# Moving state stores and row spreads from the GpSimd queue to the SyncE and ScalarE queues in a two-layer decoder step

## The chip, the cores and the metric

The kernel runs on one core of one Trainium2 chip. The metric is the device time of one launch in microseconds (us). "Before" is the kernel as it stood, timed in 3 runs.

## The reference, cut to what matters

One inference step of a two-layer decoder trunk in float32. 256 prompt tokens and 8 sampled sequences of 8 tokens (T = 320 tokens in all) go through each layer. A layer has two parallel branches that carry matrix states, HGRN2 (8 heads, 128x128 state) and mLSTM (4 heads, 256x256 state), a gated merge, and a feed-forward part: dense in layer 0, eight experts in layer 1.

```
def token_mixer(x, s_hgrn, c_m, n_m, m_m, conv_buf, ...):
    z = x @ w_in
    ...
    o_a, s_new = hgrn2_scan(q_a, key_a, log_f, v_a, s_hgrn.astype(f32))
    o_a = rms_norm_heads(o_a, ...) * jax.nn.silu(ag.astype(f32)).reshape(...)
    y_a = o_a.reshape(bsz, seq, A_WIDTH_V).astype(x.dtype) @ w_pa
    ...
    h_b, c_new, n_new, m_new = mlstm_scan(q_b, k_b, v_b, i_pre, log_fg, c_m.astype(f32), ...)
    ...
    y_b = h_b.reshape(bsz, seq, B_WIDTH).astype(x.dtype) @ w_pb
    merged = jax.nn.sigmoid(ga) * y_a + jax.nn.sigmoid(gb) * y_b
    out = merged @ w_o
```

In each scan the state is updated once per chunk, `s_new = exp(g_last) * s + k^T v` for HGRN2 and `C_new = decay * C + k^T (w v)` for mLSTM. For the 8 sampled sequences the whole chunk is their 8 tokens, so every state is read from memory once, used, updated once and written back once. The updated states are outputs (`hgrn_sample`, `c_sample`): per layer 4 MB of HGRN2 and 8 MB of mLSTM state.

## The kernel before, in words

All five engines run programs written out by hand, and they meet only through semaphores. Weights and sampled states of a layer's mixer come in units of 1 MB, in the order of the list `MIXER`, through a ring of four SBUF slots (`RING = 4`, `ring`). The load of unit i (`mixer_load`, L2360 to L2370, on the SyncE queue SP) waits until unit i-4, which lay in the same slot, is done with. For a weight unit that is a matmul of TensorE. For a state unit it is the landing of its store, since the updated state lies in the slot until it has been written to memory.

The units around the change are, in order: S0, bv, S1, bv, S2, bv, S3, bv (two sequences of HGRN2 state each, and the value weights of the mLSTM branch), C0 to C7 (one sequence of mLSTM state each), then the four units of `w_pa`. So S2 takes the slot of S0, C4 to C7 take those of C0 to C3, and the four `w_pa` units take those of C4 to C7.

A weight unit is split before TensorE uses it: ScalarE copies it to a rounded "high" part (`unit_high`, L1141, 1.9 us) and VectorE subtracts to a "rest" (`unit_rest`, L1617, 2.3 us). TensorE then does three matmuls for each product. A projection writes one of two PSUM banks (pool "G"), which is freed when its result has been copied out.

The sampled states. `hgrn_states` on TensorE (L667 to L692) reads a unit S for the output of the old state (L676) and then makes k^T v of its two sequences (L690). VectorE adds that to the decayed state in place (L2009). `sampled_mlstm` does the same for the C units (L837 and L851; VectorE L2154), two sequences at a time. VectorE puts the HGRN2 normalisation of two heads (`hgrn_norm`, L2136 to L2141) between two pairs. The matmuls of k^T v need the rows of each sequence on partitions 0, 32, 64 or 96. These are made by `spread`: eight small copies, SBUF to SBUF, 8 rows x 4 KB each, for each of `kA`, `vA`, `kB` and `vB`.

What GpSimd's queue (POOL) does before the change in a layer, in this order: memsets and the spaced-out queries `qzA`; `spread` of kA and vA once ScalarE has evacuated the last prompt state (`st`); the store of each S unit when VectorE has updated it; `spread` of kB and vB; the queries `qzB`; the store of each C unit when VectorE has updated it. Each store has a semaphore of its own (`stored`), and the load that takes the slot waits for it on SP.

ScalarE at the two places of the change: after the copy of `st` (L1402) it rounds the gate weights (L1410), which VectorE and then TensorE's `gates` wait for, and goes on evacuating projections. In the head loop of the mLSTM branch (L1461 on) it copies the prompt state of each head (L1480), and after the loop squares the HGRN2 outputs (L1486), on which TensorE's `head_sums` "rms" waits.

Of the kernel before, what the change touches and what calls it, by code (L numbers as in the profile page):

```python
# [10 lines left out]
DB, DS = 8, 8  # L11
# [4 lines left out]
HA = 8  # L16
HB = 4
# [17 lines left out]
RING = 4  # L35
# [81 lines left out]
MIXER = mixer_units()  # L117
# [70 lines left out]
def build(nc, I, O, table):  # L188
    ctx = ExitStack()
    with ctx:  # L190
# [92 lines left out]
        kA = view(a_x + 2 * H, 4, T)  # L283
# [3 lines left out]
        kTok = view(a_kt, 3, D)  # L287
# [831 lines left out]
        def _(act):  # L1119
# [239 lines left out]
            for l in range(DEPTH):  # L1359
# [6 lines left out]
                for hf in range(2):  # L1366
# [38 lines left out]
                    if hf == 0:  # L1405
                        while todo:
                            step()
                act.wait_ge(*dv_s.at("qS", l, 1))
                act.wait_ge(load["gates"], 16 * (l + 1))
                nc.scalar.activation(gwh, gw, ACT.Copy).then_inc(*ac_s.done("gates high", l))  # L1410
                step()
# [49 lines left out]
                for h in range(HB + 1):  # L1461
                    if h < HB:
                        act.wait_ge(*pe_s.at("spread", l, h, 1))
                        if h >= 2:
                            act.wait_ge(*dv_s.at("nS", l, h - 2))
                        elif l > 0:
                            act.wait_ge(*dv_s.at("nS", l - 1, HB - 1))
                        nc.scalar.activation(eb[h % 2], of(l, "spread", h, 1)[:, 0:T + NS + DB], ACT.Copy)\
                            .then_inc(*free(ac_s, l, "spread", h, 1))
                        table[("act", "eb", l, h)] = ac_s.count  # L1470
                        act.wait_ge(*dv_s.at("w", l, h))
                        nc.scalar.activation(wW[h % 2][:, 0:384], wW[h % 2][:, 0:384], ACT.Exp, scale=-1.0)\
                            .then_inc(*ac_s.done())
                        nc.scalar.activation(wW[h % 2][0:NS, 384:448], wW[h % 2][0:NS, 384:448], ACT.Exp, scale=-1.0)\
                            .then_inc(*ac_s.done("ew", l, h))
                    if h > 0:
                        act.wait_ge(*pe_s.at("cP", l, h - 1))
                        if l * HB + h > 1:
                            act.wait_ge(stored["cp"], 16 * (l * HB + h - 1))
                        nc.scalar.activation(cP, of(l, "cP", h - 1).rearrange("p (c v) -> p c v", c=2), ACT.Copy)\  # L1480
                            .then_inc(*free(ac_s, l, "cP", h - 1))
                        table[("act", "cPo", l, h - 1)] = ac_s.count

                act.wait_ge(*dv_s.at("oS", l))
                act.wait_ge(*dv_s.at("nS", l, HB - 1))
# [773 lines left out]

        @block.gpsimd  # L2260
        def _(pool):
            def spread(name, dst, rows_, l):

                for b in range(DB):
                    g = slice(32 * (b % 4), 32 * (b % 4) + DS)
                    pool.dma_start(dst[g, b // 4, :], rows_[DS * b:DS * b + DS, 2, :]).then_inc(spread_rows[name], 16)

            nc.gpsimd.memset(ident, 0.0).then_inc(*po_s.done())
            nc.gpsimd.memset(ones, 1.0).then_inc(*po_s.done())
            nc.gpsimd.memset(eps, EPS).then_inc(*po_s.done())  # L2270
# [10 lines left out]
            for l in range(DEPTH):  # L2281
                if l > 0:
                    pool.wait_ge(*ac_s.at("ln2", l - 1, KC - 1))
                for t in (Qe[0], Qe[1], Ke[0], Ke[1]):
                    nc.gpsimd.memset(t, 0.0).then_inc(*po_s.done())
                for hf in range(2):
                    if hf == 1:
                        pool.wait_ge(*ac_s.at("exp end", l, 0))
                    nc.gpsimd.memset(R, 0.0).then_inc(*po_s.done("R", l, hf))
                    if hf == 0:  # L2290

                        pool.wait_ge(*dv_s.at("qS", l, 0))
                        pool.wait_ge(*ac_s.at("scT"))
                        nc.gpsimd.memset(U[:, :, 0:UP], 0.0).then_inc(*po_s.done())
                        nc.gpsimd.tensor_copy(U[:, :, UP + SEQ:].rearrange("p c (b u) -> p c b u", b=DB)[:, :, :, 0:UP],
                                              scT[:, :, 24 * l:24 * l + 24].rearrange("p c (b r) -> p c b r", b=DB))\
                            .then_inc(*po_s.done("U", l))

                pool.wait_ge(*ac_s.at("kt", l, 1, 2))
                for i in range(2):  # L2300
                    nc.gpsimd.memset(qzA[i][:, 0:D], 0.0).then_inc(*po_s.done())
                pool.wait_ge(*po_s.last())
                pool.wait_ge(*dv_s.at("qS", l, 1))
                for i in range(2):
                    nc.gpsimd.tensor_copy(apart(qzA[i]), qS[:, :, 32 * i:32 * i + 32].rearrange("p h (b t) -> p b h t", b=4))\
                        .then_inc(*po_s.done("qzA", l))
                pool.wait_ge(*ac_s.at("st", l, 1))
                spread("kA", kA4, kTok, l)
                spread("vA", vA4, vTok, l)
                for u in range(DB // 2):  # L2310
                    pool.wait_ge(*dv_s.at("newS", l, 2 * u + 1))
                    pool.dma_start(O["hgrn_sample"][l, 2 * u:2 * u + 2].rearrange("b h k v -> k b h v"),
                                   unit_at(l, "S", u)[0].rearrange("p (b h v) -> p b h v", b=2, h=HA))\
                        .then_inc(stored[f"S{u}"], 16)
                pool.wait_ge(*dv_s.at("ktB", l, HB - 1, 2))
                spread("kB", kB4, kTB, l)
                spread("vB", vB4, vB, l)
                pool.wait_ge(*pe_s.at("nn", l, HB - 1))
                pool.wait_ge(spread_rows["kB"], 16 * DB * (l + 1))
                for i in range(2):  # L2320
                    nc.gpsimd.memset(qzB[i][:, 0:D], 0.0).then_inc(*po_s.done())
                    pool.wait_ge(*po_s.last())
                    nc.gpsimd.tensor_copy(apart(qzB[i]), qI[:, :, 32 * i:32 * i + 32].rearrange("p h (b t) -> p b h t", b=4))\
                        .then_inc(*po_s.done("qzB", l, i))
                for b in range(DB):
                    pool.wait_ge(*dv_s.at("newC", l, b))
                    pool.dma_start(O["c_sample"][l, b].rearrange("h (c k) v -> k h c v", c=2),
                                   unit_at(l, "C", b)[0].rearrange("p (h c v) -> p h c v", h=HB, c=2))\
                        .then_inc(stored[f"C{b}"], 16)

            pool.wait_ge(*pe_s.at("unit", 1, "wo", 1, 1))
            pool.wait_ge(*pe_s.at("var1", 1))
# [7 lines left out]
        def _(sp):  # L2340
# [19 lines left out]
            def mixer_load(l, i):  # L2360
# [7 lines left out]
                    sp.wait_ge(*dense_done(last_dense(i)))  # L2368
                u = MIXER[i]
                sp.dma_start(unit_dst(l, *u), unit_src(l, *u)).then_inc(unit_at(l, *u)[1], 16)  # L2370

            def experts(ps, first):

# [49 lines left out]
            for l in range(DEPTH):  # L2423
# [9 lines left out]
                for i in range(NMIXER):  # L2433
# [5 lines left out]
                        store_prompt(l, 1)  # L2439
                    if MIXER[i] == ("C", RING, 0):  # L2440
                        store_heads(l)
                    mixer_load(l, i)
                sp.wait_ge(*ac_s.at("nro", l))
                sp.dma_start(O["n_sample"][l].rearrange("b h (c d) -> (b h c) d", c=2), nrow).then_inc(stored["n"], 16)
# [79 lines left out]
```

## Time and profile before

| | |
|---|---|
| median of 3 runs | 2455.45 us (2452.58 to 2456.4) |
| the profiled execution, its own time | 2452.58 us |
| its span in the trace | 2450.8 us |
| mean granted TensorE clock | 0.941 of full speed |
| TensorE busy | 2249.1 us (92%) |
| VectorE busy | 1592.4 us (65%) |
| ScalarE busy | 1156.2 us (47%) |
| GpSimd busy | 87.7 us (4%) |
| DMA queue of SP, ScalarE | 53.0% of 16 engines, 443.88 MB |
| DMA queue of GpSimd (software_dynamic) | 3.8% of 16 engines, 27.27 MB |

The profile is one execution. Busy time of an engine excludes the time in which it issues DMAs. Where the text speaks of "issue to landing", that is from the start of the DMA instruction on its queue to the arrival of its last byte as the semaphore tells it. The 27.27 MB on GpSimd's queue are the 24 state stores of 1 MB and the 64 spread copies of 32 KB.

The parts of the span: layer 0's mixer 0 to about 610 us with the HGRN2 states at 260 to 317 us and the mLSTM states at 395 to 446 us; its dense feed-forward to about 915; layer 1's mixer to about 1560, with the same two stages some 901 us after those of layer 0; the experts to the end.

### The profile page before, as it was taken

What the parts mean: (1) busy time and instruction counts of PE and PEld (TensorE: products, weight loads), DVE (VectorE), ACT (ScalarE), POOL (GpSimd) and SP (SyncE); (2) the same over time, 40 slices, a digit from 0 to 9 for tenths busy, and PEclk for the clock granted to TensorE, in tenths of its full rate; (3) what the DMA queues carried; (4) which work ended last, traced back from release to release, by engine and by line L of the source; (5) the groups of instructions that cost most, each with busy time, mean ns of one, the idle gap of its engine ahead of it and who ended that gap; (6) DMA issues with size and microseconds to landing.
All of it is one profiled execution on the core that took longest, in us unless ns stands there. A gap on an engine that the chain in (4) does not pass through costs nothing.

```text
span 2450.8 us, 31442 instructions
## 1 busy us (share of the span) xinstructions
PE 2249.1 (92%) x13220; PEld 1966.3 (80%) x13220; DVE 1592.4 (65%) x1806; ACT 1156.2 (47%) x1156; POOL 87.7 (4%) x139
## 2 busy tenths in 40 slices
PE   7889998799799998989897899799999999999996
PEld 6788765689699987878674899778888888888884
DVE  5745756655544435664757555478898988989893
ACT  4443331244343335353321343366676766767673
POOL 1001002000000000001011000000000000000000
PEclk9999997799899998999895899899999999999998
DMA  5223534634344432223516444388999999999990
GB/s 166 69 90 95 160 97 137 221 107 155 121 138 138 147 113 86 69 91 103 188 58 209 155 136 137 132 323 321 359 336 325 366 320 351 343 325 362 325 326 23
DMA packets 288141, 473.24 MB, mean 193 GB/s; under 512 B 16618, under 2 KB 158202, under 8 KB 287992
## 3 DMA queue, kind: packets, MB, share of 16 engines
q1 hardware_dynamic: 279324, 443.88, 53.0%
q0 software_dynamic: 8576, 27.27, 3.8%
q8 instruction: 107, 1.75, 0.3%
q14 instruction: 42, 0.34, 0.0%
q10 hardware_dynamic: 92, 0.00, 0.0%
HBM read 439.10 MB, written 29.92 MB: 191 GB/s over the span
## 4 chain that ended last, share of the span: by engine, by line
PE 75%; DVE 11%; ACT 4%; issue 1%; DMA 1%; SPq 0%; DVEq 0%; ACTq 0%
PE bank L528 11%; PE bank L530 11%; PE bank L529 10%; PE bank L534 10%; PE bank L535 10%; PE bank L536 10%; PE bank L901 2%; PE bank L877 2%; DVE arena L2136 1%; PE bank L623 1%; ACT mixer_high L1141 1%; PE bank L851 1%; DVE mixer_rest L1617 1%; PE bank L713 1%; PE bank L740 1%
## 5 line engine op out<-in xcount | busy, mean ns | idle before, releaser
L1771 DVE TENSOR_TENSOR unit_rest<-weights,unit_high 128x2048 fp32r<-128x2048 f32 x198 | 452.1, 2290 | 85.8 <-ACT unit_high L1264 84.9
L1264 ACT ACTIVATE unit_high<-weights 128x2048 fp32r<-128x2048 f32 x198 | 379.3, 1919 | 159.5 <-PE bank L530 154.2
L1617 DVE TENSOR_TENSOR mixer_rest<-weights,mixer_high 128x2048 fp32r<-128x2048 f32 x96 | 219.5, 2288 | 216.6 <-ACT mixer_high L1141 216.5
L534 PE MATMUL bank<-tokens_in_high,mixer_high 128*128 128x320 f32 x896 | 285.3, 318 | 8.2 <-DVE tokens_in_rest L2253 6.4
L528 PE MATMUL bank<-unit_high,tokens_high 128*128 128x512 f32 (+1 forms) x768 | 290.5, 378 | 2.0 <-DVE tokens_rest L1777 2.0
L530 PE MATMUL bank<-unit_high,tokens_rest 128*128 128x512 f32 (+1 forms) x768 | 286.6, 373 | 0.0
L529 PE MATMUL bank<-unit_rest,tokens_high 128*128 128x512 f32 (+1 forms) x768 | 286.2, 373 | 0.0
L535 PE MATMUL bank<-tokens_in_rest,mixer_high 128*128 128x320 f32 x896 | 280.6, 313 | 0.0
L536 PE MATMUL bank<-tokens_in_high,mixer_rest 128*128 128x320 f32 x896 | 280.0, 312 | 0.0
L1141 ACT ACTIVATE mixer_high<-weights 128x2048 fp32r<-128x2048 f32 x96 | 182.9, 1907 | 136.4 <-PE bank L536 58.2
L534 PEld LDWEIGHTS bank<-tokens_in_high,mixer_high 128*128 128x128 f32 x896 | 173.3, 193 | 9.6 <-DVE tokens_in_rest L2253 6.9
L535 PEld LDWEIGHTS bank<-tokens_in_rest,mixer_high 128*128 128x128 f32 x896 | 172.0, 192 | 0.4
L536 PEld LDWEIGHTS bank<-tokens_in_high,mixer_rest 128*128 128x128 f32 x896 | 171.3, 191 | 0.0
L1771 DVE TENSOR_TENSOR unit_rest<-arena,unit_high 128x2048 fp32r<-128x2048 f32 x66 | 150.9, 2290 | 28.8 <-ACT unit_high L1264 28.7
L530 PEld LDWEIGHTS bank<-unit_high,tokens_rest 128*128 128x128 f32 x768 | 145.0, 189 | 25.9
L528 PEld LDWEIGHTS bank<-unit_high,tokens_high 128*128 128x128 f32 x768 | 145.1, 189 | 25.3 <-DVE tokens_rest L1777 2.1
L529 PEld LDWEIGHTS bank<-unit_rest,tokens_high 128*128 128x128 f32 x768 | 145.1, 189 | 23.5
L1264 ACT ACTIVATE unit_high<-arena 128x2048 fp32r<-128x2048 f32 x66 | 126.6, 1920 | 52.3 <-PE bank L530 52.3
L528 PE MATMUL bank<-unit_high,hidden_high 128*128 128x512 f32 x352 | 137.1, 390 | 1.1 <-DVE hidden_rest L1795 1.1
L530 PE MATMUL bank<-unit_high,hidden_rest 128*128 128x512 f32 x352 | 137.1, 389 | 0.0
L529 PE MATMUL bank<-unit_rest,hidden_high 128*128 128x512 f32 x352 | 137.0, 389 | 0.0
L1123 ACT ACTIVATE arena<-bank 128x320 f32<-128x320 f32 (+2 forms) x72 | 35.2, 490 | 213.0 <-PE bank L536 132.5
(401 smaller groups left out, 4427.9 us busy)
## 6 DMA issues: line engine op xcount, KB each, us to landing
weights<-in_w_in SPq DMA_DIRECT2D x72, 1024.0 KB, 5.2
weights<-in_w_ex_gate SPq DMA_DIRECT2D x67, 1024.0 KB, 6.8
weights<-in_w_ex_up SPq DMA_DIRECT2D x66, 1024.0 KB, 6.5
weights<-in_w_ex_down SPq DMA_DIRECT2D x65, 1024.0 KB, 6.9
arena<-in_w_ex_down SPq DMA_DIRECT2D x23, 1024.0 KB, 6.8
arena<-in_w_ex_up SPq DMA_DIRECT2D x22, 1024.0 KB, 7.0
arena<-in_w_ex_gate SPq DMA_DIRECT2D x21, 1024.0 KB, 7.0
weights<-in_state_mlstm_c SPq DMA_DIRECT2D x16, 1024.0 KB, 6.7
```

Of the source, the lines that this page charges most:

```text
L528: nc.tensor.matmul(out, xh, wh, start=start, stop=False)
L529: nc.tensor.matmul(out, xh, wl, start=False, stop=False)
L530: return nc.tensor.matmul(out, xl, wh, start=False, stop=stop)
L534: nc.tensor.matmul(out, wh, xh, start=start, stop=False)
L535: nc.tensor.matmul(out, wh, xl, start=False, stop=False)
L536: return nc.tensor.matmul(out, wl, xh, start=False, stop=stop)
L877: mm = nc.tensor.matmul(out[:, 0:T], ones, src[:, k, :], start=k == 0, stop=k == KC - 1)
L901: nc.tensor.matmul(bank[5 + k // 4][:, chunk(k % 4)], xtk[:, t, chunk(k)], selm[x % 2][:, t, :], start=t == 0, stop=t == 2)
L1141: nc.scalar.activation(split_at_home(l, *u)[0], place_, ACT.Copy).then_inc(*ac_s.done("unit high", l, *u))
L1264: nc.scalar.activation(high[n % MOE_SPLIT], raw[n % MOE_RAW], ACT.Copy).then_inc(mo_high, 1)
L1617: nc.vector.tensor_tensor(wl, unit_at(l, *u)[0], wh, ALU.subtract).then_inc(*dv_s.done("unit rest", l, *u))
L1771: nc.vector.tensor_tensor(rest[n % MOE_SPLIT], raw[n % MOE_RAW], high[n % MOE_SPLIT], ALU.subtract)\
```

## The change

Three edits. The kA and vA spreads go to ScalarE's queue, after the copy of the last prompt state and ahead of the rounding of the gate weights. The kB and vB spreads go to ScalarE's queue too, in the last pass of the head loop, after a wait for VectorE's last key rows. The state stores go to SP's queue: each stands directly ahead of the load that takes its slot, which waits for its landing. GpSimd keeps its memsets and the spaced-out queries.

```
@@ scalar
                 act.wait_ge(*dv_s.at("qS", l, 1))
+                for b in range(DB):
+                    g = slice(32 * (b % 4), 32 * (b % 4) + DS)
+                    act.dma_start(kA4[g, b // 4, :], kTok[DS * b:DS * b + DS, 2, :]).then_inc(spread_rows["kA"], 16)
+                    act.dma_start(vA4[g, b // 4, :], vTok[DS * b:DS * b + DS, 2, :]).then_inc(spread_rows["vA"], 16)
                 act.wait_ge(load["gates"], 16 * (l + 1))
...
+                    if h == HB - 1:
+                        act.wait_ge(*dv_s.at("ktB", l, h, 2))
+                        for b in range(DB):
+                            g = slice(32 * (b % 4), 32 * (b % 4) + DS)
+                            act.dma_start(kB4[g, b // 4, :], kTB[DS * b:DS * b + DS, 2, :]).then_inc(spread_rows["kB"], 16)
+                            act.dma_start(vB4[g, b // 4, :], vB[DS * b:DS * b + DS, 2, :]).then_inc(spread_rows["vB"], 16)
@@ gpsimd
-                pool.wait_ge(*ac_s.at("st", l, 1))
-                spread("kA", kA4, kTok, l)
-                spread("vA", vA4, vTok, l)
-                for u in range(DB // 2):
-                    pool.wait_ge(*dv_s.at("newS", l, 2 * u + 1))
-                    pool.dma_start(O["hgrn_sample"][l, 2 * u:2 * u + 2]..., unit_at(l, "S", u)[0]...)
-                        .then_inc(stored[f"S{u}"], 16)
-                pool.wait_ge(*dv_s.at("ktB", l, HB - 1, 2))
-                spread("kB", kB4, kTB, l)
-                spread("vB", vB4, vB, l)
...
-                for b in range(DB):
-                    pool.wait_ge(*dv_s.at("newC", l, b))
-                    pool.dma_start(O["c_sample"][l, b]..., unit_at(l, "C", b)[0]...).then_inc(stored[f"C{b}"], 16)
@@ sync
+            def store_states(l, name, i):
+                out = O["hgrn_sample"][l, 2 * i:2 * i + 2].rearrange("b h k v -> k b h v") if name == "S" else \
+                    O["c_sample"][l, i].rearrange("h (c k) v -> k h c v", c=2)
+                last = 2 * i + 1 if name == "S" else i
+                sp.wait_ge(*dv_s.at("newS" if name == "S" else "newC", l, last))
+                sp.dma_start(out, unit_dst(l, name, i, 0)).then_inc(stored[f"{name}{i}"], 16)
...
+                    if i >= RING and MIXER[i - RING][0] in ("S", "C"):
+                        store_states(l, *MIXER[i - RING][0:2])
                     mixer_load(l, i)
```

SP's queue before, in layer 0, from the loads of S2 to those of `w_pa` (`stored_C0` is the landing of the store of C0, which GpSimd issues):

```order
L2370 DMA weights<-in_state_mlstm_c 128x8x256 [waits stored_C0]
L2370 DMA weights<-in_state_mlstm_c 128x8x256 [waits stored_C1]
L2370 DMA weights<-in_state_mlstm_c 128x8x256 [waits stored_C2]
L2370 DMA weights<-in_state_mlstm_c 128x8x256 [waits stored_C3]
L2370 DMA weights<-in_w_pa 128x8x256 [waits stored_C4]
```

The same place after the change, where L2365 is the store and L2358 the load:

```order
L2365 DMA out_c_sample<-weights 128x8x256 [waits vector_steps]
L2358 DMA weights<-in_state_mlstm_c 128x8x256 [waits stored_C0]
L2365 DMA out_c_sample<-weights 128x8x256 [waits vector_steps]
L2358 DMA weights<-in_state_mlstm_c 128x8x256 [waits stored_C1]
L2365 DMA out_c_sample<-weights 128x8x256 [waits vector_steps]
L2358 DMA weights<-in_state_mlstm_c 128x8x256 [waits stored_C2]
```

A store now stands behind the load that waited for the store before it. Before, GpSimd issued both stores of a pair one after the other, whatever SP waited for. The pattern goes on to C7 and the fourth `w_pa` unit. The four S stores stand in the same way ahead of the loads of S2, S3, C0 and C2.

ScalarE's queue at the first place, from the last evacuation of key rows; before:

```order
L1141 ACTIVATE mixer_high_58<-weights 128x2048 [waits tensor_steps,ring_full3]
L1402 ACTIVATE arena<-bank 128x512 [waits stored_st,tensor_steps]
L1410 ACTIVATE gates_high<-arena 128x64
```

and the difference with the change there, of whose sixteen DMAs the first four stand here:

```order
 L1402 ACTIVATE arena<-bank 128x512
-L1410 ACTIVATE gates_high<-arena 128x64
+L1411 DMA arena<-arena 8x1024
+L1412 DMA arena<-arena 8x1024
+L1411 DMA arena<-arena 8x1024
+L1412 DMA arena<-arena 8x1024
```

After the sixteen, ScalarE comes to the gate weights (now L1414) and to the next projection's evacuation.

## Rows read from the trace of the kernel before

**Rows 1.** The page: busy time (us, share, instructions), and the chain by engine.
```profile
PE 2249.1 (92%) x13220; PEld 1966.3 (80%) x13220; DVE 1592.4 (65%) x1806; ACT 1156.2 (47%) x1156; POOL 87.7 (4%) x139
...
PE 75%; DVE 11%; ACT 4%; issue 1%; DMA 1%; SPq 0%; DVEq 0%; ACTq 0%
```
**Rows 2.** Timeline, SP, 276 to 280 and 408 to 428 us: start, duration, instruction.
```profile
277.86 0.70 SPq L2370 DMA_DIRECT2D weights<-in_state_hgrn  x1
278.60 2.02 SPq L2370 DMA_DIRECT2D weights<-in_w_in  x1
...
409.63 0.38 SPq L2370 DMA_DIRECT2D weights<-in_state_mlstm_c  x1
413.33 0.38 SPq L2370 DMA_DIRECT2D weights<-in_state_mlstm_c  x1
...
426.66 0.37 SPq L2370 DMA_DIRECT2D weights<-in_state_mlstm_c  x1
```
**Rows 3.** Timeline, POOL, 150 to 620 us; in brackets idle before and releaser.
```profile
233.57 8.36 POOL L2266 DMA_DIRECT2D arena<-arena  x16 [6.42 <-ACT gates_high L1410]
271.37 1.20 POOL L2312 DMA_DIRECT2D out_hgrn_sample<-weights  x1 [29.44 <-DVE weights L2009]
...
378.20 8.21 POOL L2266 DMA_DIRECT2D arena<-arena  x16 [60.89 <-DVE arena L2094]
...
404.25 1.82 POOL L2327 DMA_DIRECT2D out_c_sample<-weights  x2 [15.08 <-DVE weights L2154]
```
**Rows 4.** Issue to landing (last column, median us), issues at 271.37, 306.45 and 404.25.
```profile
out_hgrn_sample<-weights POOLq DMA_DIRECT2D x1, 1024.0 KB, 6.4
...
weights<-in_state_mlstm_c SPq DMA_DIRECT2D x1, 1024.0 KB, 5.7
...
out_c_sample<-weights POOLq DMA_DIRECT2D x1, 1024.0 KB, 5.4
```
**Rows 5.** The same, both loads at 306.45 to 307.3; the output at 2445.19.
```profile
weights<-in_state_mlstm_c SPq DMA_DIRECT2D x2, 1024.0 KB, 7.0
...
out_y_prompt<-arena SPq DMA_DIRECT2D x1, 1024.0 KB, 4.2
```
**Rows 6.** Timeline, PE, 418 to 436 us.
```profile
419.47 1.93 PE L837 MATMUL bank<-weights,arena 128*32 128x256 f32 x16 [0.97 <-DMA weights<-in_state_mlstm_c]
...
434.23 2.00 PE L851 MATMUL bank<-arena 8*128 8x256 f32 x16
```
**Rows 7.** Timeline, DVE, 438 to 473 us.
```profile
438.99 2.72 DVE L2154 SCALAR_TENSOR_TENSOR weights<-weights,arena,bank 128x512 f32<-128x512 f32 x4
...
467.15 2.29 DVE L1617 TENSOR_TENSOR mixer_rest<-weights,mixer_high 128x2048 fp32r<-128x2048 f32 x1 [1.51 <-ACT mixer_high L1141]
469.36 0.48 DVE L2183 COPY arena<-bank 128x320 f32<-128x320 f32 x1
472.18 0.49 DVE L2183 COPY arena<-bank 128x320 f32<-128x320 f32 x1 [2.34 <-PE bank L536]
```
**Rows 8.** Windows: us, busy per engine, granted clock, DMA share, GB/s.
```profile
409.00:423.00 14.00, 9.19 (x56) 5.36 (x58) 12.61 (x17) 0.94 (x2) 1.76 (x2) 0.53 0.98 315
```
**Rows 9.** Timeline, ACT 286 and PE 291 us: the unit behind S2.
```profile
286.87 1.91 ACT L1141 ACTIVATE mixer_high<-weights 128x2048 fp32r<-128x2048 f32 x1 [5.23 <-DMA weights<-in_w_in]
...
291.15 0.80 PE L528 MATMUL bank<-mixer_high,tokens_in_high 128*128 128x512 f32 x1 [3.60 <-DVE mixer_rest L1617]
```
**Rows 10.** Timeline, ACT, 233 to 240 and 384 us.
```profile
233.15 0.25 ACT L1410 ACTIVATE gates_high<-arena 128x64 fp32r<-128x64 f32 x1
...
239.72 0.39 ACT L1173 ACTIVATE arena<-bank 128x256 f32<-128x256 f32 x1 [3.02 <-PE bank L536]
...
384.81 2.34 ACT L1486 ACTIVATE arena<-arena 128x2560 f32<-128x2560 f32 x1 [1.47 <-DVE arena L2122]
```
**Rows 11.** Timeline, ScalarE's DMA queue, start of the kernel.
```profile
1.42 0.26 ACTq L1337 DMA_DIRECT2D arena<-in_b_fg  x1
1.72 0.32 ACTq L1338 DMA_DIRECT2D arena<-in_state_mlstm_m  x1
```

More of the change, by code:

```diff
@@ L2261, in _ @@
         def _(pool):
-            def spread(name, dst, rows_, l):
-                for b in range(DB):
-                    g = slice(32 * (b % 4), 32 * (b % 4) + DS)
-                    pool.dma_start(dst[g, b // 4, :], rows_[DS * b:DS * b + DS, 2, :]).then_inc(spread_rows[name], 16)
             nc.gpsimd.memset(ident, 0.0).then_inc(*po_s.done())
@@ L2306, in _ @@
                         .then_inc(*po_s.done("qzA", l))
-                pool.wait_ge(*ac_s.at("st", l, 1))
-                spread("kA", kA4, kTok, l)
-                spread("vA", vA4, vTok, l)
-                for u in range(DB // 2):
-                    pool.wait_ge(*dv_s.at("newS", l, 2 * u + 1))
-                    pool.dma_start(O["hgrn_sample"][l, 2 * u:2 * u + 2].rearrange("b h k v -> k b h v"),
-                                   unit_at(l, "S", u)[0].rearrange("p (b h v) -> p b h v", b=2, h=HA))\
-                        .then_inc(stored[f"S{u}"], 16)
-                pool.wait_ge(*dv_s.at("ktB", l, HB - 1, 2))
-                spread("kB", kB4, kTB, l)
-                spread("vB", vB4, vB, l)
                 pool.wait_ge(*pe_s.at("nn", l, HB - 1))
@@ L2324, in _ @@
                         .then_inc(*po_s.done("qzB", l, i))
-                for b in range(DB):
-                    pool.wait_ge(*dv_s.at("newC", l, b))
-                    pool.dma_start(O["c_sample"][l, b].rearrange("h (c k) v -> k h c v", c=2),
-                                   unit_at(l, "C", b)[0].rearrange("p (h c v) -> p h c v", h=HB, c=2))\
-                        .then_inc(stored[f"C{b}"], 16)
             pool.wait_ge(*pe_s.at("unit", 1, "wo", 1, 1))
```

## The prediction

> **What bounds the kernel now.** I read the page first. TensorE is busy 92% of the span and carries 75% of the chain that ended last [rows 1]. GpSimd is busy 4%, so relieving it gains nothing by itself. The question is what waits for GpSimd's DMAs, and that is to be seen in the timelines of the two state stages, once per layer, where a load waits for a store.
>
> Stage S, 260 to 317 us. GpSimd issues the store of S0 at 271.37 [rows 3], it takes 6.4 us to land [rows 4], and SP issues the load of S2 at 277.86 and behind it a value unit at 278.60 [rows 2]. ScalarE waits for that unit until 286.87, and TensorE stands for 3.60 us until 291.15 [rows 9]. So here the store's latency is on the path.
>
> Stage C, 395 to 446 us. GpSimd issues both stores of a pair at 404.25 [rows 3]; the first lands 5.4 us later [rows 4]. The loads of C4 and C5 go out at 409.63 and 413.33, 3.70 us apart, that of C7 at 426.66 [rows 2]. TensorE waits 0.97 us for C5, until 419.47 [rows 6]. VectorE goes from block to block without a wait: its third update, that of C6 and C7, starts at 438.99 with no idle time before it [rows 7], 4.76 us after TensorE began the matmuls for it at 434.23 [rows 6]. VectorE is the bound of this stage and TensorE runs ahead of it, at a granted clock of 0.53, near its lower level of 1.2 GHz [rows 8]. The DMA engines are 0.98 busy there. There are some 4 us of cover between the arrival of a state and VectorE's need of it, and no more.
>
> **The spreads on ScalarE.** Sixteen DMA instructions go to each of two places in each layer. GpSimd takes 8.36 us for sixteen, 0.52 each [rows 3]. ScalarE's own queue shows 0.26 and 0.32 us, 0.30 from start to start [rows 11]; I take 0.30, as it is the same queue, so 4.8 us for sixteen. The other end is 0.52. First place: ScalarE is at the gate weights at 233.15, and an evacuation of two copies starts at 239.72, after 3.02 us of idle time, when TensorE ends a projection and wants the other bank [rows 10]; the pair of copies that frees that bank ended at 236.7. With the sixteen, the gate weights begin at 238.0; with 0.25 for them and 0.6 for that pair, now behind the sixteen, the bank is free at 238.9, 0.8 us ahead of need. At 0.52 each it would be 242.3, and TensorE stands 2.6 us. Second place: the wait for VectorE's key rows ends at 378.2, as GpSimd's does now [rows 3]; sixteen end at 383.0; the copy of the last prompt state takes 0.6; the squares that TensorE waits for start at 384.81, after 1.47 us idle for VectorE [rows 10]. Slack 1.2 us. At 0.52 they would start 2.3 us late. So nothing at 0.30, 4.9 us per layer at 0.52, and the turn is at 0.35 to 0.38 a DMA. No gain is to be had from earlier rows: GpSimd's second sixteen end at 386.4 [rows 3], and TensorE comes to the mLSTM states only after the squares at 384.81 to 387.15 and eight head sums.
>
> **Stage S.** The store of S0 is issued by SP, which stands idle there. The store on GpSimd's queue spends 1.20 us in its instruction [rows 3]; SP needs 0.70 for a state of the same shape [rows 2]; SP also has some 0.3 us less between VectorE's end and the issue. I take 0.8 us. The bounds are 0 (a store on SP lands as late as now) and 2.2 (it lands in 4.2 us like the 1 MB output store of SP [rows 5], instead of 6.4). TensorE's 3.60 us wait shrinks by as much. After it TensorE and VectorE follow each other, so the gain stays. Stores S1 to S3 feed loads that nobody waits for at once. **-0.8 per layer.**
>
> **Stage C.** Now SP does store C0, wait for landing, load C4, store C1, wait, load C5, store C2, and so on. Each step is a load with a store right behind it in the same queue, and the next load can't go before that store has landed. The nearest row is two loads in a row on SP: the first lands after 5.7 us [rows 4], the mean of both is 7.0 [rows 5], so the second takes 8.3 after its own issue, 0.4 later: 8.7 for the pair. A store may be quicker at the end than a load; the output store's 4.2 us against 5.7 [rows 4, 5] would make the step 8.7 - 1.5 = 7.2. Both ends stand; I take 8.4, near the pair, as it is the same size and 1 KB pieces. Now the loads of C4 and C5 are 3.70 us apart and the next pair is ready with VectorE; VectorE sets the pace now, 13.33 us for two states by the loads of C5 and C7 [rows 2], 6.7 each. A step of 8.4 is slower than that.
> Issue times: store C0 at 404.2, landed 408.5 (4.3, between 4.2 and 5.4), then loads at 408.5 (C4), 416.9 (C5), 425.3 (C6), 433.7 (C7). C5 lands at 422.6; TensorE needs 1.9 us for its product and 1.0, half of 2.00, for the first k^T v [rows 6]: 425.5. VectorE's second update is due 13.3 us ahead of the third, at 425.7: in time. C7 lands at 439.4, and is ready for VectorE at 442.3 instead of 438.99 [rows 7]: **+3.3 us**. Behind VectorE's third update stand the norms, then ScalarE's copy of the old-state product, which TensorE waits for: all shifts.
> The w_pa units: loads at 442.1, 450.5, 458.9 and 467.3. The first three still come in time. The fourth lands at 472.7 (5.4); ScalarE's rounding (1.9), VectorE's subtraction (2.3, L1617) and then its copy of a projection (0.48) end at 477.4. VectorE does these in order: in the trace the subtraction is at 467.15 and the copy behind it at 469.36, and TensorE wants that bank when it ends the projection copied at 472.18 [rows 7]. Shifted by 3.3 it wants it at 475.5, so it stands another **1.9 us**. Together +5.2 per layer. With a step of 7.5 it is 3 x 0.9 less for C7, +0.6, and nothing at w_pa. With 8.7 it is +4.2 and +3.1, so +7.3. Each tenth of a microsecond in the step costs 0.7 us a layer.
>
> The skill has a rule against my reading. The Trainium skill, DMA: Bandwidth & Descriptors, section Issuing engines are not separate DMA queues: all queues run on the same 16 engines and interleave, so another issuing engine changes only the time of issue. By that the stage would cost nothing, which is the first rival below. The trace agrees as to the engines (0.98 busy with both queues [rows 8]), but the loads 3.70 us apart [rows 2] show that two issuers also let a pair of stores overlap a load, and SP alone waits in between.
> The same page, section Latency and other measured facts, gives about 0.6 us to the first byte for SP's and ScalarE's DMAs and 1 us for GpSimd's; a gain of 0.4 per layer in stage S by it, an estimate, where I take 0.8 from rows.
>
> **The sum.** Per layer -0.8 + 5.2 + 0 = +4.4, and the stage repeats in layer 1: +8.8, and 9 in round figures. The profiled execution took 2452.58 us, 2.9 below the median of 2455.45, and its span is 2450.8. On it the result is 2461.6; against the median **2464.5**.
>
> **The rivals.**
> 1. The queue doesn't matter: the store runs beside the load in front of it, or is done soon behind it, step 7.2 to 7.7. For it: the output store's 4.2 us. Then C costs 0 to 1 a layer, S gives 0.8: within 2 us, 2455. Against: the pair of loads at 8.7.
> 2. Faster. The S store on SP lands in 4.2 us, and the unit behind S2 lands 2.2 us earlier, and the next load shares less with GpSimd's second store: 2.8 us a layer, out of TensorE's 3.60 [rows 9], with a C step under 7.5. That is -5.6, 2450. The point from which it decides: a gain in S of over 2.5 us with no wait in C. Against: a load of S has smaller pieces than the output.
> 3. ScalarE's DMAs cost 0.52 us like GpSimd's, because sixteen in a row fill a queue: 4.9 us a layer on top, 2474. For it: SP's issue of 2.02 us behind a state load [rows 2]. Against: these are 32 KB.
> That the change doesn't do what it says is seen nowhere: GpSimd's queue holds no DMA any more, and each load's wait stands behind its store.
>
> **How the numbers follow.** A measurement of this kernel tells 0.2%, 4.9 us, from no change. Chances: forecast 0.50 (2460 to 2471 by the step), rival 1 0.22, rival 2 0.10, rival 3 0.18. Slower by over 0.2%: 0.50 + 0.18 = 0.68; within 0.2%: 0.22; faster: 0.10. The range takes in rival 1 and most of rival 3: 2453 to 2474.
>
> **What would show it.** In the trace after, SP's loads of C4, C5, C6 and C7 should stand 8.4 us apart, instead of in pairs 3.7 apart; TensorE should wait for the state C7 and VectorE at L2154 for TensorE before the update of C6 and C7, 3 us or so; there should be a wait of VectorE for the fourth w_pa unit's rounding. S2's load should come 0.8 us earlier after VectorE's update than now. ScalarE's sixteen DMAs should end within 5 us, with no new wait of TensorE at the gates or the head sums. The forecast is wrong if the loads stand under 7.6 us apart, or if ScalarE's DMAs take over 0.38 us each.

## The result and the profile after

The changed kernel takes 2493.46 us (median of 4 runs, 2489.67 to 2495.3) against 2454.01 us of the kernel before in the same comparison (4 runs, 2452.31 to 2456.4): ratio 1.0158, 95% interval 1.0141 to 1.0176. That is 39.5 us slower. The forecast was slower by 9 us, 2464.5 us, with a range to 2474 us. The direction was right, the size was short by a factor of four, and the time lies outside the range.

The page of the changed kernel: its span, the busy times, the chain by engine, the DMA packets. They answer to [rows 1].

```profile
span 2493.3 us, 31440 instructions
PE 2257.2 (91%) x13220; PEld 1967.8 (79%) x13220; DVE 1593.3 (64%) x1806; ACT 1156.3 (46%) x1156; POOL 31.1 (1%) x51
PE 74%; DVE 7%; ACT 5%; DMA 4%; ACTq 2%; issue 1%; SPq 0%; DVEq 0%
DMA packets 313739, 473.22 MB, mean 190 GB/s; under 512 B 15594, under 2 KB 189946, under 8 KB 313592
```

TensorE is busy 8 us longer than in [rows 1] though it has the same 13220 matmuls, VectorE and ScalarE are busy as before: no work was added, the 42.5 us of the span are waits and a slower clock. The chain names two new waits. "ACTq 2%" is ScalarE's queue issuing DMAs while the end of the program depends on it, 0% before. "DMA 4%" was 1%. GpSimd went from 87.7 us to 31.1 us, and nobody gained by it.

To see where the time went, the start of each VectorE instruction in the profile of before was subtracted from the start of the same instruction in the other one. The table shows this offset in us at seven places of a layer, for the changed kernel and for the experiments below. The places: ahead of the spreads of kA and vA (225 us in the profile of before), behind the gates (247), at the peak of the HGRN2 state stage (305), behind it (333), behind the first updates of the mLSTM states (404), behind those of C6 and C7 (446) and behind the `w_pa` units (479). In layer 1 they are the same from behind the gates on (1148 to 1380), and the last column is the end of its mixer. A profile is one execution; offsets of 0.7 to 1.6 us, either way, ahead of the first place, where nothing was changed, are its scatter.

| kernel | layer 0: 225 | 247 | 305 | 333 | 404 | 446 | 479 | layer 1: 1148 | 1206 | 1234 | 1305 | 1347 | 1380 | 1550 |
|---|---|---|---|---|---|---|---|---|---|---|---|---|---|---|
| changed kernel | 1.3 | 8.5 | 6.3 | 8.8 | 11.4 | 18.2 | 20.3 | 25.7 | 23.2 | 25.8 | 28.6 | 36.3 | 39.4 | 39.5 |
| e1, both spreads on ScalarE | 0.7 | 8.0 | 7.8 | 7.8 | 10.6 | 10.6 | 10.7 | 17.9 | 17.7 | 17.8 | 21.9 | 21.9 | 21.5 | 21.6 |
| e2, C stores on SP | 1.6 | 1.6 | 1.8 | 1.8 | 1.8 | 8.5 | 12.1 | 12.0 | 10.4 | 12.7 | 12.7 | 20.3 | 25.2 | 25.2 |
| e3, S stores on SP | -1.4 | -1.4 | -3.4 | -0.8 | -0.9 | -0.9 | -1.1 | -1.3 | -3.4 | -0.8 | -0.8 | -0.8 | -1.1 | -1.0 |
| e9, e3 with S0's store late | 1.1 | 1.1 | 2.0 | 1.9 | 1.8 | 1.8 | 1.6 | 1.2 | 2.0 | 1.9 | 1.9 | 1.9 | 1.5 | 1.7 |

In the changed kernel layer 0 loses 7.2 us at the gates, nothing in sum over the HGRN2 stage, 2.6 at the head sums and 8.9 from there to the end of `w_pa`; 1.7 of it come back before the feed-forward part (18.6 at 627). Layer 1 loses the same at the first three places, 7.1, nothing and 2.8 us, and 10.9 at the last (28.6 to 39.5).

**The gates.** ScalarE and its queue in the changed kernel, 233 to 246 us, with twelve of the sixteen DMAs left out (start, duration, instruction, in brackets idle before and what ended it); below it the first matmul of TensorE behind its wait, and ScalarE's evacuation of the first gates.

```profile
233.99 0.60 ACT L1402 ACTIVATE arena<-bank 128x512 f32<-128x512 f32 x1 [2.17 <-PE bank L658]
234.00 0.76 ACTq L1411 DMA_DIRECT2D arena<-arena  x1
234.79 0.64 ACTq L1412 DMA_DIRECT2D arena<-arena  x1
...
243.39 0.63 ACTq L1411 DMA_DIRECT2D arena<-arena  x1
244.05 0.63 ACTq L1412 DMA_DIRECT2D arena<-arena  x1
245.02 0.26 ACT L1414 ACTIVATE gates_high<-arena 128x64 fp32r<-128x64 f32 x1 [10.43 <-issue]
...
245.81 0.42 PE L534 MATMUL bank<-tokens_in_high,gates_high 128*4 128x320 f32 x1 [4.79 <-ACT arena L1175]
...
251.81 0.52 ACT L1420 ACTIVATE arena<-bank,arena 4x320 f32<-4x320 f32 x1 [5.76 <-PE bank L536]
```

A DMA of 8 rows x 4 KB holds ScalarE's queue for 0.63 us, and they start 0.66 apart, so sixteen hold it from 234.00 to 244.68: 10.7 us where the forecast had 4.8. The rounding of the gate weights, at 233.15 in [rows 10], comes at 245.02. TensorE had not waited at all here and now stands 4.79 us.

**The head sums.** The same at the second place: the queue is full from 386.75 to 397.31, and only then come the copy of the last prompt state and the squares that TensorE waits for.

```profile
386.75 0.65 ACTq L1491 DMA_DIRECT2D arena<-arena  x1
...
396.68 0.63 ACTq L1492 DMA_DIRECT2D arena<-arena  x1
397.41 0.60 ACT L1484 ACTIVATE arena<-bank 128x512 f32<-128x512 f32 x1 [13.84 <-issue]
397.91 2.33 ACT L1496 ACTIVATE arena<-arena 128x2560 f32<-128x2560 f32 x1
...
400.29 7.27 PE L713 MATMUL bank<-arena 128*128 128x320 f32 x16 [7.26 <-ACT arena L1496]
```

In the kernel before, the same matmuls and two microseconds of them (granted clock, DMA share and GB/s are the last three columns):

```profile
387.20 7.65 PE L713 MATMUL bank<-arena 128*128 128x320 f32 x16 [2.99 <-ACT arena L1486]
388.00:390.00 2.00, 2.00 (x5) 1.15 (x4) 0.00 (x0) 1.23 (x3) 1.11 (x2) 0.50 0.00 0
```

TensorE waited 2.99 us for the same squares, so the wait grew by 4.3 us.

**The mLSTM states.** SP's queue in the changed kernel, from the store of C0 to the second `w_pa` load: L2365 is a store, L2358 a load.

```profile
415.43 0.37 SPq L2365 DMA_DIRECT2D out_c_sample<-weights  x1
419.86 0.38 SPq L2358 DMA_DIRECT2D weights<-in_state_mlstm_c  x1
420.28 0.58 SPq L2365 DMA_DIRECT2D out_c_sample<-weights  x1
428.82 0.38 SPq L2358 DMA_DIRECT2D weights<-in_state_mlstm_c  x1
...
437.74 0.38 SPq L2358 DMA_DIRECT2D weights<-in_state_mlstm_c  x1
...
446.77 0.38 SPq L2358 DMA_DIRECT2D weights<-in_state_mlstm_c  x1
...
455.76 0.38 SPq L2358 DMA_DIRECT2D weights<-in_w_pa  x1
...
464.65 0.38 SPq L2358 DMA_DIRECT2D weights<-in_w_pa  x1
```

The loads stand 8.89 to 9.03 us apart, where [rows 2] has 3.70 inside a pair and 13.33 for two. Issue to landing (last column) of the load at 419.86 and the store 0.42 us behind it, and then what waits for them: TensorE for C5 and for C7, VectorE for the third update and for the third and fourth `w_pa` units.

```profile
weights<-in_state_mlstm_c SPq DMA_DIRECT2D x1, 1024.0 KB, 6.2
out_c_sample<-weights SPq DMA_DIRECT2D x1, 1024.0 KB, 8.5
...
435.04 1.93 PE L837 MATMUL bank<-weights,arena 128*32 128x256 f32 x16 [5.12 <-DMA weights<-in_state_mlstm_c]
453.15 1.94 PE L837 MATMUL bank<-weights,arena 128*32 128x256 f32 x16 [6.85 <-DMA weights<-in_state_mlstm_c]
...
457.21 1.41 DVE L2164 SCALAR_TENSOR_TENSOR weights<-weights,arena,bank 128x512 f32<-128x512 f32 x2 [4.17 <-PE bank L851]
481.74 2.29 DVE L1627 TENSOR_TENSOR mixer_rest<-weights,mixer_high 128x2048 fp32r<-128x2048 f32 x1 [4.28 <-ACT mixer_high L1141]
489.34 2.29 DVE L1627 TENSOR_TENSOR mixer_rest<-weights,mixer_high 128x2048 fp32r<-128x2048 f32 x1 [4.51 <-ACT mixer_high L1141]
```

In [rows 6] the wait for C5 was 0.97 us, and in [rows 7] VectorE's third update had none.

### The profile page after: what moved, and what is told of

It reads as the page before. It is cut to its first block, busy times and chain, and to the rows that moved or that the text cites. A ratio compares the mean times of both kernels' runs of the same rounds, so it can differ in the third digit from the quotient of the medians.

```text
span 2493.3 us, 31440 instructions
## 1 busy us (share of the span) xinstructions
PE 2257.2 (91%) x13220; PEld 1967.8 (79%) x13220; DVE 1593.3 (64%) x1806; ACT 1156.3 (46%) x1156; POOL 31.1 (1%) x51
## 4 chain that ended last, share of the span: by engine, by line
PE 74%; DVE 7%; ACT 5%; DMA 4%; ACTq 2%; issue 1%; SPq 0%; DVEq 0%
PE bank L528 11%; PE bank L530 11%; PE bank L529 11%; PE bank L534 9%; PE bank L535 9%; PE bank L536 9%; DMA out_c_sample<-weights 3%; PE bank L901 2%; ACT mixer_high L1141 2%; PE bank L877 2%; DVE mixer_rest L1627 1%; PE bank L623 1%; PE bank L713 1%; PE bank L740 1%; PE bank L851 1%
```

## The experiments

The theory at this point: two causes of like size, the price of a DMA on ScalarE's queue at two places, and the chain load, store, landing in SP's queue. The rival to each is that the engine or the number of queues matters as such. All times are medians beside the kernel before on the same chip.

**e1: the spreads alone.** Both spreads on ScalarE as in the change, all stores on GpSimd as before.

> The kernel before with both groups of spreads on ScalarE's queue; the state stores stay on GpSimd. Theory (the loss has separate parts that add up): ScalarE spends 0.66 us on each of sixteen DMAs, 10.5 us at each place, which costs 7.3 us a layer at the gates and 3 to 4 at the head sums: +21 us, ratio 1.009. Rival (the serial chain of stores on SP carries the loss, and what the spreads delay is slack that the chain takes anyway): within 5 us of before.

Measured: 2473.25 against 2453.53 us, ratio 1.0075 [1.006, 1.009], +19.7 us. By the table, 7.3 and 2.8 us in layer 0, 7.2 and 4.1 in layer 1. The rival, within 5 us of before, falls. Half of the whole loss comes from two edits that the forecast had at nothing.

**e5: the first place alone.** Only kA and vA on ScalarE.

```
+                    act.dma_start(kA4[...], kTok[...]).then_inc(spread_rows["kA"], 16)
+                    act.dma_start(vA4[...], vTok[...]).then_inc(spread_rows["vA"], 16)
@@ gpsimd
-                spread("kA", kA4, kTok, l)
-                spread("vA", vA4, vTok, l)
```

> The kernel before with only the kA and vA spreads on ScalarE's queue (the place at the gates), all else on GpSimd. Theory (each place has its own price, the time by which sixteen DMAs of 0.66 us outrun the idle time of ScalarE): 7.3 us a layer, +15 us, ratio 1.006; the rest of the 19.7 us of both places belongs to the head sums. Rival (the first delay is absorbed before the mLSTM stage, the loss of both together comes mostly at the head sums): under +5 us.

Measured: 2466.95 against 2454.49 us, 1.0043 [1.0027, 1.0058], +12.5 us, its interval 6.6 to 14.2. The rival, under 5 us, falls; the +15 of the theory is a little above the interval, though the profile alone has 7.2 and 6.9 us at the two gates. The gates are 6 to 7 us a layer of e1's 10.

**e6: half as many.** At both places the eight key copies on ScalarE, the eight value copies stay with GpSimd.

```
@@ scalar, first place; the second in the same way
+                    act.dma_start(kA4[...], kTok[...]).then_inc(spread_rows["kA"], 16)
@@ gpsimd
-                spread("kA", kA4, kTok, l)
                 spread("vA", vA4, vTok, l)
```

> The kernel before with the eight key copies of each spread on ScalarE and the eight value copies on GpSimd: half the DMAs at each of the two places. Theory of a threshold: eight take 5.3 us, which fits the idle time of ScalarE at both places (some 5.8 us at the gates, 6.0 at the head sums), so 0 to +2 us. Rival (the price is proportional to the DMAs, because ScalarE's work or its waits are slowed by each): half of +19.7, +10 us.

Measured: 2454.07 against 2454.49 us, 0.9997 [0.9988, 1.0006]. ScalarE and its queue at the first place:

```profile
232.69 5.42 ACTq L1411 DMA_DIRECT2D arena<-arena  x8
238.16 0.26 ACT L1413 ACTIVATE gates_high<-arena 128x64 fp32r<-128x64 f32 x1 [4.88 <-issue]
...
239.75 0.39 ACT L1173 ACTIVATE arena<-bank 128x256 f32<-128x256 f32 x1 [0.94 <-PE bank L536]
```

Eight cost 5.4 us, and the next evacuation is still released by TensorE, at 239.75 as in [rows 10], with 0.94 us to spare. The rival, +10 us, falls. The forecast worked with 4.8 us in this place and called it free: that much of it holds. It is the count times the price that matters, not that ScalarE issues.

**e7: the spreads on SP.** Is 0.63 us ScalarE's price or that of the copy?

```
@@ sync
+                    if MIXER[i] == ("bv", 0, 0) and MIXER[i - 1][0] == "S":
+                        sp.wait_ge(*ac_s.at("st", l, 1))
...
+                            sp.dma_start(kA4[...], kTok[...]).then_inc(spread_rows["kA"], 16)
```

> The kernel before with both groups of spreads on SP's queue, behind the load of S1 and ahead of the last prompt state's store, stores on GpSimd. Theory (0.63 us is what this copy of 8 rows costs any sequencer that issues it, and the loss was only where ScalarE had work behind it): SP shows 0.63 us each too, with nothing urgent behind, -1 to +3 us. Rival A (ScalarE is the slow issuer): 0.3 us each on SP. Rival B (rows made by these queues land late or hold up the loads): over +8 us.

Measured: 2453.45 against 2454.49 us, 0.9999 [0.9989, 1.0009]: no change. SP's queue:

```profile
234.48 0.65 SPq L2448 DMA_DIRECT2D arena<-arena  x1
...
235.86 0.62 SPq L2448 DMA_DIRECT2D arena<-arena  x1
```

The same copy costs 0.62 us on SP. So the price goes with the DMA, on either of these two queues, and SP computes nothing that could be late by it.

**e2: the mLSTM stores alone.** Only the C stores on SP, alternating with the loads as in the change.

> The kernel before with only the eight mLSTM state stores of a layer moved to SP, each ahead of the load that takes its slot. Theory: loads 8.9 to 9.0 us apart whatever happens before, 6.8 us a layer by the last pair of states and 2 more at the w_pa units: +17 us, ratio 1.007. Rival (the chain is long only because the spreads on ScalarE made it start late or because of the S stores in the same queue): loads 7.5 apart, under +4 us.

Measured: 2475.19 against 2453.53 us, 1.0084 [1.0069, 1.01], +21.7 us. SP's loads stand 9.0 us apart (410.21, 419.19, 428.20, 437.17), TensorE waits 5.19 us for C5 and 6.65 for C7. So the long step is there with the spreads and the S stores on GpSimd, and the rival's 7.5 falls. The table has +6.7 at C6 and C7, +3.6 at `w_pa` in layer 0; in layer 1 the two together are 12.5. The other half of the loss is here.

**e3: the HGRN2 stores alone.**

```
@@ sync
+                    if i >= RING and MIXER[i - RING][0] in ("S",):
+                        store_states(l, *MIXER[i - RING][0:2])
                     mixer_load(l, i)
```

> The kernel before with only the four HGRN2 state stores of a layer moved to SP. Theory: the store lands 1.1 us sooner and TensorE's wait for the unit behind S2 shrinks by 1 to 2 us a layer: -2 to -4 us, ratio 0.9985. Rival (the gain is made good at the next wait, since GpSimd's store overlapped the loads): 0, ratio 1.000.

Measured: 2455.5 against 2453.53 us, 1.0009 [1.0, 1.0018], +2.0 us, a miss of the -2 to -4 expected; by the interval it is 0 to +4.4, so the rival's 0 is at its edge. The table shows both halves: 2.0 us gained by 305, 2.6 lost again by 333, and the same in layer 1. What takes it back stands in rows of the clock. Windows of 4 us and TensorE's longest row in the stretch; e3 is 2 to 3.4 us further on in its work at the same time. e3:

```profile
304.00:308.00 4.00, 4.00 (x11) 3.03 (x11) 4.00 (x14) 0.00 (x0) 0.00 (x0) 0.50 0.83 265
320.00:324.00 4.00, 4.00 (x9) 2.25 (x9) 0.00 (x0) 2.05 (x6) 0.00 (x0) 0.61 0.90 280
...
319.69 12.08 PE L740 MATMUL bank<-arena 128*128 128x320 f32 x32 [0.97 <-issue]
```

and the kernel before:

```profile
304.00:308.00 4.00, 2.54 (x32) 2.11 (x29) 3.39 (x5) 0.55 (x1) 0.00 (x0) 0.93 0.57 153
320.00:324.00 4.00, 3.03 (x15) 1.97 (x16) 0.00 (x0) 3.65 (x5) 0.00 (x0) 1.00 0.42 125
...
321.96 10.65 PE L740 MATMUL bank<-arena 128*128 128x320 f32 x32 [0.97 <-issue]
```

The same 32 matmuls, with the same 0.97 us of idle time before them, take 12.08 us instead of 10.65, at 0.61 instead of full clock: 1.4 of the 2.6 us. The other 1.1 stand ahead of it, in 304 to 308, where e3 has 0.50, the level of 1.2 GHz. Behind the same wait of 1.46 us (it ends at 303.52 in e3 and at 306.93 before) twelve gaps between matmuls are 0.43 us long in e3 and seven before; the next ones are 0.23. The gain has a part of clock too: behind its wait at 289 e3 has 6 matmuls 0.43 us apart, the low level (0.23 at the high one), before had 12, which is 6 x 0.2 = 1.2 of the 2.0; only 0.8 is the earlier load.

**e9: is it the moment that decides the clock?** e3 with the first store held back by one VectorE instruction of 2.3 us.

```
                 sp.wait_ge(*dv_s.at("newS" if name == "S" else "newC", l, last))
+                if i == 0:
+                    sp.wait_ge(*dv_s.at("unit rest", l, *SPLIT[LATE[1]]))
```

> HGRN2 stores on SP as in the run of those alone, but the store of S0 in addition waits for VectorE's next instruction, a subtraction of 2.3 us, so it is issued 2.3 us later. Theory (after this wait TensorE's granted clock falls and rises again by what it did before, and gives back what was gained): the unit behind S2 comes 1.2 us later than in the kernel before, 3.4 later than in the run of S stores alone, and by 333 us after the start at most 1 us of the difference to before is left; the time is within 2 us of before. Rival (time gained or lost here goes straight into the end): 1.2 us a layer later than before and 3.4 a layer later than the S run, +2.4 and +7 us in all.

Measured: 2458.7 against 2453.37 us, 1.0018 [1.0009, 1.0027], +5.3 us, 2.2 to 6.6 by the interval. The theory's time, within 2 us, was missed; the rival's +2.4 is at the low edge of the interval. The profile: 1.7 us late at 289 instead of 1.2, 0.9 at 305 and 0.8 at 333, where the theory had at most 1; layer 1 has nearly the same. TensorE's row in e9:

```profile
323.84 10.65 PE L740 MATMUL bank<-arena 128*128 128x320 f32 x32 [0.97 <-issue]
```

So in this profile the matmuls run at full clock with a later arrival, and in e3's with an earlier one they don't. The theory (the time of this stretch is nearly the same for a small shift either way) is borne out for the gain and only half for the loss: 0.8 of 1.7 us was made up. But this profile is not a typical execution of e9. It took 2454.79 us at a mean granted clock of 0.940 and shows 0.6 of the +5.3; nine of the eleven runs took 2456.8 to 2460.7 us at 0.938 or 0.939, where eleven of before's fifteen have 0.940 to 0.942. So most runs of e9 lose clock as well, at a place that no profile shows, and the moment of the arrival is not shown to decide it. For e3 the clock stands firmer: all eleven runs have 0.937 or 0.938.

**e4: all stores on SP, but in pairs.** GpSimd issues only the spreads.

```
+                    if i >= RING and MIXER[i - RING][0] == "C" and MIXER[i - RING][1] % 2 == 0:
+                        store_states(l, "C", MIXER[i - RING][1])
+                        store_states(l, "C", MIXER[i - RING][1] + 1)
                     mixer_load(l, i)
```

> All state stores on SP, spreads on GpSimd, but the mLSTM stores of a pair go out one after the other, ahead of both loads. Theory (only the alternation of store, wait, load makes the step long): loads of a pair 3 to 4 us apart as before, VectorE without a wait in the C stage, the gain of the S stores remains: -2 to -5 us, ratio 0.9985. Rival (a store on SP's queue is itself slow, or holds up the loads behind it): VectorE waits for states, +5 to +15 us.

Measured: 2456.13 against 2453.53 us, 1.001 [1.0001, 1.0019], +2.6 us, e3's loss and nothing for the C stage. The rival, +5 to +15 us, falls; the theory's -2 to -5 is a miss too, as it counted on the gain of the S stores. Its claim on the C stage holds: the offset is 1.6 us at 404 and at 446. SP's queue in e4, and the window of 27 us over the first two pairs:

```profile
405.58 1.03 SPq L2367 DMA_DIRECT2D out_c_sample<-weights  x2
410.13 4.13 SPq L2360 DMA_DIRECT2D weights<-in_state_mlstm_c  x2
419.02 1.04 SPq L2367 DMA_DIRECT2D out_c_sample<-weights  x2
...
405.00:432.00 27.00, 17.72 (x128) 10.65 (x120) 24.32 (x31) 1.88 (x4) 0.00 (x0) 0.63 0.95 302
```

and as long a window over three steps of the changed kernel:

```profile
420.00:447.00 27.00, 17.00 (x98) 9.66 (x96) 21.95 (x29) 1.41 (x3) 0.00 (x0) 0.53 0.74 234
```

Same queue, same DMAs, another order: 0.95 of the DMA engines and 302 GB/s instead of 0.74 and 234. In the changed kernel they run dry once in each step, as SP can't send the next load before the store it has just sent has landed: the load goes out at 428.82, and in 428 to 430 the engines are 0.13 and 0.08 busy, microsecond by microsecond. This is the reading of the C stage, and it is shown: one issuer is enough if the two stores go ahead of the two loads.

**e8: the C stores on ScalarE's queue, in pairs.** S stores on SP, spreads on GpSimd.

```
@@ scalar, in the head loop of the state stage
+                        for b in (h, h + 1):
+                            act.wait_ge(*dv_s.at("newC", l, b))
+                            act.dma_start(O["c_sample"][l, b]..., unit_at(l, "C", b)[0]...).then_inc(stored[f"C{b}"], 16)
```

> Spreads on GpSimd, HGRN2 stores on SP, and the mLSTM stores on ScalarE's queue, both of a pair as soon as VectorE has updated them; only the loads stay on SP. Theory (the loss in the C stage is SP's alternation of store, wait and load, not the kind of queue): loads in pairs 3 to 4 us apart, no wait of VectorE in the stage, -2 to +3 us. Rival (stores by hardware queues compete worse with the loads): C5 and C7 late by 3 us or more, +5 to +12 us.

Measured: 2455.38 against 2454.49 us, 0.9997 [0.9988, 1.0006]. Two stores hold ScalarE's queue 1.06 us in a stage where ScalarE has little to do, and that is hidden. The rival, +5 to +12 us, falls.

**e10: the change with the stores in pairs.** Everything as in the changed kernel, but the C stores as in e4.

> The changed kernel with one thing undone: on SP both mLSTM stores of a pair go out ahead of both loads; the spreads stay on ScalarE, the HGRN2 stores on SP. Theory (parts add up): what the spreads cost alone, +20 us to before, 1.008, and no wait of VectorE for states. Rival (SP as the only queue costs more once the spreads have shifted the stage): +30 us or more.

Measured: 2474.03 against 2453.37 us, 1.008 [1.0065, 1.0095], +20.7 us, as the theory had it; the rival, +30, falls. Undoing the alternation alone gives back 39.5 - 20.7 = 18.8 us; what stays is e1's 19.7 and 1 more. The parts add up: 19.7 + 21.7 + 2.0 = 43.4 against 39.5, each known to 2 to 4 us.

No version is faster than the kernel before; e6, e7 and e8 equal it.

## Why the prediction fell short

**Right: GpSimd's queue was no bound.** e7 takes the spreads from it, e4 the stores, and neither gains.

**Wrong: the price of a DMA on ScalarE's queue, "I take 0.30, as it is the same queue".** This is the largest miss. The two rows behind it are loads of a few bytes [rows 11]; the copies to be moved are 8 rows x 4 KB. They take 0.63 us, and 0.66 from start to start, which lies beyond the upper end too: 0.52, GpSimd's price for the very same copy [rows 3]. It is also beyond the 0.38 that the forecast named as a sign of being wrong. The mechanism was right. The turn, 0.35 to 0.38 us for each of sixteen, is 5.6 to 6.1 us in all; the runs put it between the 5.4 us of e6, free with 0.94 to spare, and 10.7. With 0.66 its own sum for the gates is 233.2 + 10.6 + 0.25 + 0.6 = 244.6 for the free bank against 239.7, 4.9 us, and TensorE waited 4.79. The third rival named this and put 4.9 us a layer on it; e1 shows 10.

**Wrong: that a wait costs its own length.** At the gates TensorE waits 4.79 us and the layer loses 7.2. The difference is the clock behind the wait. Windows of the changed kernel and then of before, over the gate matmuls:

```profile
246.00:252.00 6.00, 6.00 (x28) 2.94 (x27) 0.00 (x0) 0.24 (x2) 0.00 (x0) 0.60 0.26 83
```

```profile
239.00:244.00 5.00, 5.00 (x36) 3.09 (x35) 0.00 (x0) 1.02 (x3) 2.93 (x6) 1.00 0.72 192
```

Behind the 4.79 us of idle time the first eighteen matmuls start 0.27 us apart, the later ones and those of before 0.15: 18 x 0.12 = 2.2 us, and 4.8 + 2.2 = 7.0. The Trainium skill, TensorE: Matmul & The Clock Gate, section HAM oscillation — how this bites in real kernels, describes such idle gaps as the cause of a lowered clock; the rows here agree, with 0.60 behind the gap. At the head sums TensorE already waited 2.99 us before and ran at 0.50 behind it, so the longer wait of 7.26 has less to spoil: in the changed kernel and e1 it loses 2.6 to 4.1 us, less than its 4.3.

**Right in kind, short in size: stage C.** Forecast were steps of 8.4 us, C5 in time, C7 3.3 us late and the fourth `w_pa` unit another 1.9, in sum 5.2 a layer. In e2, layer 0, it is 6.7 and 3.6, and the whole is 21.7 us for two layers. Term by term for C7: three steps of 9.0 instead of 8.4 are 1.8; its load lands 6.2 us after issue instead of 5.7, 0.5; from TensorE's start on it (443.39) to VectorE's update (447.44) it is 4.05 instead of 2.9, 1.1; together 3.4, and 3.3 + 3.4 = 6.7. The root is the store's landing: 8.5 us behind a load, more than the second of two loads (8.3 by [rows 4, 5]), where the forecast had 8.0. "A store may be quicker at the end than a load" is true of a store that has the engines for itself, 4.4 us for C0's, and not of one behind a load. C5 was not in time either: in the changed kernel TensorE waits 5.12 us for it, and the offset of VectorE's update behind it grows by 2.6 us (1.8 to 4.4 at 425 in e2); that is part of the 6.7. And two `w_pa` units are late, not one, as the steps of 9.0 carry on through them.

**Right, and then undone: stage S.** The load of S2 was to come 0.8 us earlier. The store lands in 5.3 us on SP instead of 6.4 [rows 4], and in e3 the unit behind S2 starts 0.8 us earlier than the offset ahead of it. "After it TensorE and VectorE follow each other, so the gain stays" is the step that failed here: in e3 the stage moves by 2.0 and gives 2.6 back, 2.5 of it in rows of a lower clock, so that 0.6 us a layer is lost. Of ten such stages with the S stores on SP at their earliest (two layers of the changed kernel, e3, e4, e8 and e10) nine show a gain of 1.8 to 2.5 us and a loss of 2.4 to 2.7 behind it; layer 0 of e10 shows neither beyond 0.5.

**The first rival fell.** Its step was to be 7.2 to 7.7 us, and it is 9.0. The Trainium skill, DMA: Bandwidth & Descriptors, section Issuing engines are not separate DMA queues, has it that another issuing engine changes only the time of issue. As to the engines the runs agree: in e4 one queue moves 302 GB/s, and two did 298 over as long a window of the same stage of before. What fell is the reading that by this rule the stage would cost nothing. A time of issue has a price of its own here: at each place 10.7 us of it stand in front of ScalarE's work, and in stage C a store can go only behind a load that has waited.

```profile
404.00:431.00 27.00, 20.20 (x132) 11.99 (x128) 24.23 (x31) 1.88 (x4) 3.58 (x4) 0.56 0.93 298
```

**The range.** The forecast and its third rival were held as alternatives. They are independent, and both came: with the high ends that the text itself had, 7.3 - 0.8 + 4.9 = 11.4 a layer, the sum was 2478, slower by 22.8 us where 39.5 were measured. No part stayed within its high end: the spreads took 19.7 us and not 9.8 (e1), stage C 21.7 and not 14.6 (e2; steps of 9.0, above the 8.7 of that end), stage S +2.0 and not -1.6 (e3). These are 20.6 us more, and the parts add up to 3.9 more than the whole.

## What to carry to other kernels

Before a DMA goes to the queue of an engine that computes, take the issue time of that very shape from a row, multiply by the count and compare with the idle time in front of the next instruction that somebody waits for; eight copies at each of two places a layer were free here, and sixteen cost 20 us in two layers. A queue that waits for the landing of its own store shouldn't alternate loads and stores: send the stores that are ready first, then the loads. A new wait of TensorE can cost more than its length, by the clock behind it (4.8 us cost 7.2), or less where the clock was low already (4.3 cost 2.6 to 4.1). A small gain ahead of TensorE can be lost to the clock in the same way, so look at the granted clock in the windows behind each wait before counting on either.

## What the runs showed of the hardware

- A copy of 8 rows x 4 KB inside SBUF takes 0.63 us to issue on ScalarE's queue and 0.62 on SP's, where GpSimd's shows 0.52 [rows 3]. The 1 MB loads and stores of mLSTM states take 0.37 to 0.58, so the price doesn't follow the bytes. What it follows was not tried.
- The first 1 MB mLSTM store of a pair lands in 4.5 us on SP (e4; 4.4 for C0's in the changed kernel) and in 5.4 on GpSimd [rows 4], the store of S0 in 5.3 (e3) against 6.4.
- The same stores are cut into more packets by SP's queue: 300429 in e2 against 288141, so 12288 more for sixteen C stores, 768 each, and in e3 14336 more for eight S stores, 1792 each. The bytes are the same, and with the stores in pairs (e4, 314765 packets) the C stage is as fast as before.
- TensorE's clock behind an idle time depends on more than its length: with 0.97 us of idle time before them the same matmuls ran at full clock in one kernel and at 0.61 in another whose work ahead was 2 us earlier. What decides it stays open.
